# Hybrid decoder layer on eight cores: weights stored in DRAM as the images of their buffers instead of as matrices

## The chip, the cores and the metric

The kernel runs on all 8 cores of one Trainium2 chip, each core on its own share of the tokens, with no traffic between them. The metric is the device time in microseconds of the slowest core, median of the runs shown. Cores 0 to 3 lie on one die, 4 to 7 on the other.

## What is computed

One layer of a hybrid decoder, for 4 prompts of 2048 tokens and 128 sample tokens. The model width is 2048, the MLP width 8192. Cut to what matters here:

```
proj = rmsnorm(x) @ w_in                        # w_in 2048 x 5136
qkv (3072 columns), gate (1024), a, b (8 + 8), u (1024) = split(proj)
o_a  = gated delta rule over heads of 128 (chunked; causal conv and silu on qkv first)
o_b  = causal pooling of u, then w_pool (4 x 256 x 256)
x    = x + rmsnorm(concat(o_a, o_b) @ w_out)    # w_out 2048 x 2048
ff   = square(relu(rmsnorm(x) @ w_up)) @ w_down # w_up 2048 x 8192, w_down 8192 x 2048
x    = x + rmsnorm(ff)
```

All inputs and weights are f32 in DRAM. The matmuls run on bf16 weights.

## The kernel before

Each core computes 1024 prompt tokens and 16 sample tokens ("main", 1040 tokens). Since the delta rule carries a state, a core also computes the 1024 tokens ahead of its own ("pre"), but of those only k, v and what the state needs.

**Stages, in order of time.** Norm and transpose of the pre tokens (x tiles of 128 tokens are loaded by SP, two buffers `xt`); projection of the pre tokens; eight chunks of the delta rule; norm of the main tokens; projection of the main tokens, gate and pooling; eight more chunks; the sample tokens' recurrence; the output projection; a norm; the MLP in eight groups G of 1024 hidden columns; the last norm and the stores.

**Weight units.** Every weight matmul takes its weights from two buffers `wbuf` of 128 partitions x 4096 bf16. A unit is 256 columns of `w_in`, `w_out` or `w_up` (all 2048 rows: 16 row blocks of 128, so 16 x 256 values for each partition), or 1024 rows x 256 columns of `w_down` (8 x 256 values for each partition). There are 140 units: 36 of `w_in`, 8 of `w_out`, and eight times 4 of `w_up` followed by 8 of `w_down`. GpSimd's queue loads them in that order. The load of unit i waits (`mm`) until TensorE is done with unit i - 2, so that one load at most runs ahead of the unit that is computed. The DMA converts f32 to bf16 on its way. TensorE waits for a unit's load (`w_d`) at its first matmul, in `feat` (L395, features on the partitions) or `tok` (L408, tokens on the partitions).

**Units of very different length.** In the pre stage the q columns and the u columns are wanted for the last 16 tokens alone: four units at the stage's start and four at its end have 32 matmuls of 16 columns each (the "halo" units). Between them stand eight full units of k and v. In the MLP a `w_up` unit has 64 matmuls of 512 columns and 32 of 16, a `w_down` unit 72 of 256. Where group G ends and G + 1 begins, a `w_up` unit is loaded while the last `w_down` unit is computed ("a group boundary" below; there are seven).

**Other traffic.** SP's queue carries everything else: x tiles (`xload`, L1478), the stores of the conv's results (`proj`, L1488; their buffers `fo` alternate, so a store has to land before the second conv after it writes, L755 to L760), and the loads for a chunk (`chunk_loads`, L1497 and L1498), of which the first ones wait until all those stores have landed. The conv itself is VectorE work (L791 and L795, three steps).

Of the kernel before, what the change touches and what calls it, by code (L numbers as in the profile page):

```python
# [11 lines left out]
D = 2048  # L12
NIN = 5136
# [145 lines left out]
def build_program():  # L159
    nc = bass.Bass("TRN2", target_bir_lowering=False)  # L160
    dt_in = lambda n, s: nc.dram_tensor(n, s, F32, kind="ExternalInput")
# [2 lines left out]
    st_gdn = dt_in("st_gdn", [TS, 8, 128, 128])  # L164
    st_conv = dt_in("st_conv", [TS * 3, 3072])
    st_pool = dt_in("st_pool", [TS * 15, 1024])
    w_in = dt_in("w_in", [D, NIN])
    w_pool = dt_in("w_pool", [4, 256, 256])
    w_out = dt_in("w_out", [D, D])
    w_up = dt_in("w_up", [D, 4 * D])  # L170
    w_down = dt_in("w_down", [4 * D, D])
    rows_bc = dt_in("rows_bc", [128, RB])
    nrm_post = dt_in("nrm_post", [2, 128, D])
    pvec_d = dt_in("pvec", [128, PV])
# [17 lines left out]
    with ExitStack() as st:  # L192
# [18 lines left out]
        wbuf = [sb("wbuf%d" % i, [128, 16 * 256], BF16) for i in H2]  # L211
        wab = sb("wab", [128, 16, 16], BF16)
# [93 lines left out]
        w_d = [sem("w_d0"), sem("w_d1")]  # L306
        w_c = sem("w_c")
# [52 lines left out]
        def _(e):  # L360
# [51 lines left out]
            def chunk(ci):  # L412
# [30 lines left out]
                for hh in H2:  # L443
                    if ci:
                        e.wait_ge(ga[hh], A(ci - 1, "oaT" if ci > 8 else "Sbf"))
                        e.wait_ge(gd[hh], V(ci - 1, "oab" if ci > 8 else "S2"))
                    _, th = bank(hh)
                    for h4 in range(4):
                        h = hh * 4 + h4
                        e.transpose(out=th[:, h4 * 128:(h4 + 1) * 128], in_=kt[:, h, :], identity=identb[:])  # L450
                        ins = e.transpose(out=th[:, 512 + h4 * 128:512 + (h4 + 1) * 128], in_=vt[:, h, :], identity=identb[:])
                    ins.then_inc(gp[hh], 1)
# [14 lines left out]
                for hh in H2:  # L467
                    e.wait_ge(ga[hh], A(ci, "km"))
                    e.wait_ge(gd[hh], V(ci, "L0"))
                    _, th = bank(hh)  # L470
                    for h4 in range(4):
                        ins = e.transpose(out=th[:, h4 * 128:(h4 + 1) * 128], in_=Lm[0][:, hh * 4 + h4, :], identity=identb[:])
                    ins.then_inc(gp[hh], 1)
# [91 lines left out]
                if main:  # L565
                    for hh in H2:
                        e.wait_ge(gd[hh], V(ci, "oab"))
                        _, th = bank(hh)
                        for h4 in range(4):
                            ins = e.transpose(out=th[:, h4 * 128:(h4 + 1) * 128], in_=oab[:, hh * 4 + h4, :], identity=identb[:])  # L570
                        ins.then_inc(gp[hh], 1)
# [864 lines left out]
        @block.gpsimd  # L1436
        def _(e):
            def aff(t, pattern, cm, op, fill, k):
                e.wait_ge(c_pool, k)
                e.affine_select(out=t[:], in_=t[:], pattern=pattern, compare_op=op, fill=fill, base=0, channel_multiplier=cm).then_inc(c_pool, 1)  # L1440

            e.memset(identf[:], 1.0).then_inc(c_pool, 1)
            e.memset(utri[:], 1.0).then_inc(c_pool, 1)
            e.memset(lstr[:], 1.0).then_inc(c_pool, 1)
            e.memset(negs[:], 0.0).then_inc(c_pool, 1)
            e.memset(negi[:], 0.0).then_inc(c_pool, 1)
            e.memset(onesf[:], 1.0).then_inc(c_pool, 1)
            e.memset(onesb[:], 1.0).then_inc(c_pool, 1)
            e.memset(epst[:], EPS).then_inc(c_pool, 1)
            aff(identf, [[-1, 128]], 1, ALU.is_equal, 0.0, 1)  # L1450
            aff(utri, [[1, 128]], -1, ALU.is_ge, 0.0, 2)
            aff(lstr, [[-1, 128]], 1, ALU.is_gt, 0.0, 3)
            aff(negs, [[-1, 128]], 1, ALU.is_gt, NEG, 4)
            aff(negi, [[1, 128]], -1, ALU.is_ge, NEG, 5)
            e.dma_start(out=wab[:], in_=w_in.ap()[:, 4096:4112].rearrange("(k p) n -> p k n", p=128)).then_inc(w_c, 16)
            e.dma_start(out=wpl[:], in_=w_pool.ap().rearrange("g (c p) d -> p g c d", p=128)).then_inc(w_c, 16)
            for i, u in enumerate(UNITS):
                if i >= 2:
                    e.wait_ge(mm, UNITS[i - 2]["end"])
                if u["kind"] == "w_down":  # L1460
                    G, n8 = u["c0"]
                    e.dma_start(out=wbuf[i % 2][:, 0:2048].rearrange("p (k n) -> p k n", k=8),  # L1462
                                in_=w_down.ap()[G * 1024:(G + 1) * 1024, n8 * 256:(n8 + 1) * 256].rearrange("(k p) n -> p k n", p=128)).then_inc(w_d[i % 2], 16)
                else:
                    src = {"w_in": w_in, "w_out": w_out, "w_up": w_up}[u["kind"]]
                    e.dma_start(out=wbuf[i % 2][:, :].rearrange("p (k n) -> p k n", k=16),  # L1466
                                in_=src.ap()[:, u["c0"]:u["c0"] + 256].rearrange("(k p) n -> p k n", p=128)).then_inc(w_d[i % 2], 16)


        @block.sync  # L1470
# [156 lines left out]
def _prep(inputs):  # L1627
    f = lambda k: np.ascontiguousarray(np.asarray(inputs[k], dtype=np.float32))
    xp = f("x_prompt"); xs = f("x_sample")
    conv_w = f("conv_w")[0]  # L1630
    pvec = np.zeros((128, PV), np.float32)
    pvec[:, PV_CONV:PV_CONV + 96] = conv_w.reshape(4, 24, 128).transpose(2, 1, 0).reshape(128, 96)
    pvec[:, PV_PREMIX:PV_PREMIX + 16] = f("norm_pre_mix")[0].reshape(16, 128).T
    pvec[:, PV_PREMLP:PV_PREMLP + 16] = f("norm_pre_mlp")[0].reshape(16, 128).T
    pvec[:, PV_PSCALE:PV_PSCALE + 8] = f("pool_scale")[0].reshape(8, 128).T
    pvec[:, PV_GDNOUT] = f("norm_gdn_out")[0]
    nrm_post = np.stack([np.broadcast_to(f("norm_post_mix")[0], (128, D)), np.broadcast_to(f("norm_post_mlp")[0], (128, D))]).copy()
    shared = dict(w_in=f("w_in")[0], w_pool=f("w_pool")[0], w_out=f("w_out")[0], w_up=f("w_up")[0], w_down=f("w_down")[0],
                  pvec=pvec, nrm_post=nrm_post)
    maps = []  # L1640
    for c in range(8):
        b, s = c // 2, c % 2
        xall = np.zeros((NT, D), np.float32)
        if s == 1:
            xall[0:TP] = xp[b, 0:TP]
        xall[TP:2 * TP] = xp[b, s * TP:(s + 1) * TP]
        xall[2 * TP:] = xs[c * TS:(c + 1) * TS, 0]
        rows = np.zeros((RB,), np.float32)
        rows[RB_GDNOUT:RB_GDNOUT + 128] = f("norm_gdn_out")[0]
        rows[RB_ALOG:RB_ALOG + 8] = f("a_log")[0]  # L1650
        rows[RB_DT:RB_DT + 8] = f("dt_bias")[0]
        for g in range(4):
            pos = s * TP + np.arange(16)
            rows[RB_INVC + g * 16:RB_INVC + (g + 1) * 16] = 1.0 / np.minimum(pos + 1, 2 << g)
        m = dict(shared)
        m.update(xall=xall, rows_bc=np.broadcast_to(rows, (128, RB)).copy(),
                 st_gdn=f("state_gdn")[0, c * TS:(c + 1) * TS], st_conv=f("state_conv")[0, c * TS:(c + 1) * TS].reshape(TS * 3, 3072),
                 st_pool=f("state_pool")[0, c * TS:(c + 1) * TS].reshape(TS * 15, 1024))
        maps.append(m)
    return maps  # L1660
# [31 lines left out]
```

## Time and profile before

| | |
|---|---|
| median of 3 runs | 3098.39 us (3096.8 to 3100.09) |
| the profiled execution: its own time | 3097.1 us |
| the profiled execution: span of its slowest core | 3095.4 us (core 4; the others 3074.2 to 3091.1) |
| granted TensorE clock, mean | 0.842 |
| TensorE busy (matmuls) | 2209.0 us, 71% |
| weight loads (software queue) | 226528 packets, 113.85 MB written, 30.7% of 16 DMA engines |
| all other DMA (hardware queue) | 108025 packets, 115.96 MB, 12.8% |
| HBM read | 300.43 MB |

Times are of the slowest core's profile. The span is some 1.7 us less than the execution's own time. A packet in the DMA rows is one contiguous run that one of the core's 16 DMA engines moves. Its share is the time that the packets took, over 16 engines and the stretch; since packets of one engine overlap a little, it can be over 100%. MB are those written.

### The profile page before, as it was taken

The page shows a single profiled execution, that of the slowest core. Times are in us where ns is not written, and L with a number is a line of the kernel's source. Part 1 is how long each engine was busy: PE and PEld are TensorE (multiplying, and loading weights), DVE is VectorE, ACT ScalarE, POOL GpSimd, SP SyncE. Part 2 cuts the span into 40 slices and gives each one's busy share as a digit, 9 for nine tenths or more (in the row PEclk, how much of TensorE's full clock was granted, in tenths as well). Part 3 has the DMA queues.
Part 4 walks back from the last instruction along what each step waited for, and adds up shares of the span by engine and source line. Part 5 has one row for each costly group of instructions (what it writes and reads, how often), then busy time and mean ns, then how long its engine had stood idle before and what let it go on. Part 6 is the DMA issues. An engine that isn't in the chain of part 4 may idle for free.

```text
span 3095.4 us, 49023 instructions; the slowest of 8 cores (3074.2 to 3095.4 us)
## 1 busy us (share of the span) xinstructions
PE 2209.0 (71%) x18182; PEld 1569.1 (51%) x18182; DVE 1335.4 (43%) x2672; ACT 814.3 (26%) x1837; POOL 147.4 (5%) x159
## 2 busy tenths in 40 slices
PE   2684666589886465655571971699999999999980
PEld 2334555444552354554471861374766757567570
DVE  4584555678714355555424015231322313223145
ACT  3363444456521234444300123201010010100102
POOL 0100000000000000000000000000000000000000
PEclk9996787689997577777655985799999999999995
DMA  6775001236653300100247454355545465455536
GB/s 146 99 115 81 15 15 35 84 61 103 98 89 51 81 18 19 34 18 18 54 123 217 85 82 156 79 58 66 69 59 72 58 72 70 55 69 62 69 48 207
DMA packets 334783, 232.93 MB, mean 75 GB/s; under 512 B 60084, under 2 KB 316404, under 8 KB 327974
## 3 DMA queue, kind: packets, MB, share of 16 engines
q0 software_dynamic: 226528, 113.85, 30.7%
q1 hardware_dynamic: 108025, 115.96, 12.8%
q8 instruction: 151, 2.47, 0.3%
q14 instruction: 79, 0.65, 0.1%
HBM read 300.43 MB, written 44.50 MB: 111 GB/s over the span
## 4 chain that ended last, share of the span: by engine, by line
PE 53%; DVE 18%; DMA 13%; issue 8%; ACT 7%; DVEq 1%; SPq 0%; ACTq 0%; POOLq 0%
PE pb L408 20%; PE pb L395 18%; DVE arena L795 3%; DMA wbuf<-w_up 3%; PE pb L504 2%; PE pb L679 2%; DVE arena L904 2%; PE pb L458 2%; DMA xt<-xall 2%; DMA xt<-y_mid 2%; PE pb L459 1%; DVE arena L760 1%; DVE arena L1000 1%; PE pb L505 1%; PE pb L487 1%
## 5 line engine op out<-in xcount | busy, mean ns | idle before, releaser
L395 PE MATMUL pb<-hT,wbuf 128*128 128x512 bf16 (+1 forms) x5376 | 849.5, 316 | 97.7 <-DMA wbuf<-w_in 54.8
L395 PEld LDWEIGHTS pb<-hT,wbuf 128*128 128x128 bf16 x5376 | 404.2, 99 | 546.9 <-issue 139.4
L408 PE MATMUL pb<-wbuf,arena 128*128 128x256 bf16 (+1 forms) x5760 | 647.4, 274 | 45.8 <-DMA arena<-sc_mixT 33.3
L408 PEld LDWEIGHTS pb<-wbuf,arena 128*128 128x128 bf16 (+1 forms) x5760 | 548.2, 97 | 143.4 <-issue 75.9
L1430 ACT ACTIVATE arena<-pb 128x512 bf16<-128x512 f32 (+1 forms) x192 | 81.2, 457 | 903.3 <-PE pb L395 903.3
L1155 DVE TENSOR_TENSOR arena<-arena,pb 128x256 f32<-128x256 f32 (+1 forms) x504 | 211.5, 420 | 248.6 <-PE pb L408 248.4
L1142 DVE TENSOR_TENSOR arena<-arena 128x512 bf16<-128x512 bf16 (+1 forms) x192 | 59.5, 337 | 462.0 <-ACT arena L1430 462.0
L795 DVE SCALAR_TENSOR_TENSOR arena<-arena,pvec_sb 128x512 f32<-128x512 f32 x240 | 180.3, 751 | 25.7 <-DVE arena L795 0.9
L904 DVE CAST arena<-pb 128x512 bf16<-128x512 f32 x192 | 124.8, 685 | 56.1 <-PE pb L487 55.5
L504 PE MATMUL pb<-arena 128*128 128x128 bf16 x768 | 108.6, 222 | 46.3 <-DVE arena L904 45.2
L504 PEld LDWEIGHTS pb<-arena 128*128 128x128 bf16 x768 | 74.4, 99 | 69.9 <-issue 59.9
L505 PE MATMUL pb<-arena,identb 128*128 128x128 bf16 x768 | 108.7, 223 | 0.0
L1286 ACT ACTIVATE arena<-pb 128x512 bf16<-128x512 f32 x160 | 86.8, 595 | 73.1 <-PE pb L494 72.0
L371 PE MATMUL pb<-identb,xb 128*128 128x128 bf16 (+1 forms) x208 | 23.0, 299 | 106.4 <-DVE xb L729 56.4
L458 PE MATMUL pb<-lstr,arena 128*128 128x128 f32 x256 | 74.2, 387 | 16.4 <-DVE arena L872 16.4
L1466 POOL DMA_DIRECT2D wbuf<-w_in x36 | 41.1, 1144 | 892.3 <-PE pb L395 821.3
L1462 POOL DMA_DIRECT2D wbuf<-w_down x64 | 55.9, 874 | 575.2 <-PE pb L408 357.3
L371 PE MATMUL pb<-identb,arena 128*128 128x128 bf16 (+1 forms) x208 | 23.0, 299 | 82.8 <-DVE arena L1134 63.0
L994 DVE TENSOR_SCALAR st1h<-st1h 128x1 f32<-128x1 f32 (+1 forms) x18 | 2.7, 153 | 183.7 <-ACT xb L1345 183.7
L1415 ACT ACTIVATE arena<-pb 128x256 f32<-128x256 f32 (+1 forms) x72 | 27.5, 382 | 201.7 <-PE pb L408 201.7
L1200 ACT ACTIVATE arena<-arena 128x512 f32<-128x512 f32 x80 | 50.4, 630 | 107.8 <-DVE arena L795 107.7
L487 PE MATMUL pb<-arena 128*128 128x128 bf16 x768 | 63.4, 223 | 20.0 <-DVE arena L895 20.0
(258 smaller groups left out, 2717.9 us busy)
## 6 DMA issues: line engine op xcount, KB each, us to landing
wbuf<-w_in POOLq DMA_DIRECT2D x36, 1024.0 KB, 11.7
wbuf<-w_up POOLq DMA_DIRECT2D x32, 1024.0 KB, 11.2
wbuf<-w_down POOLq DMA_DIRECT2D x64, 512.0 KB, 5.8
xt<-xall SPq DMA_DIRECT2D x24, 1024.0 KB, 6.9
wbuf<-w_out POOLq DMA_DIRECT2D x8, 1024.0 KB, 9.0
o_gdn_s<-arena SPq DMA_DIRECT2D x4, 2048.0 KB, 10.5
y_mid<-arena SPq DMA_DIRECT2D x8, 1024.0 KB, 4.8
xt<-y_mid SPq DMA_DIRECT2D x8, 1024.0 KB, 6.6
```

The source lines that it names most:

```text
L395: ins = e.matmul(out=pb[b % 8][:, 0:s["n"]], lhsT=wbuf[s["unit"] % 2][:, kc * 256 + s["j"] * 128:kc * 256 + (s["j"] + 1) * 128], rhs=hT[:, ...
L408: ins = e.matmul(out=pb[b % 8][0:r, 0:256], lhsT=src[:, kc, s["t"] * 128:s["t"] * 128 + r], rhs=wbuf[s["unit"] % 2][:, kc * 256:(kc + 1) * ...
L458: e.matmul(out=o, lhsT=GU[:, hh * 4 + h4, :], rhs=lstr[:], start=True, stop=False)
L487: ins = e.matmul(out=t[:, h4 * 128:(h4 + 1) * 128], lhsT=LTm[c][:, h, :], rhs=Lm[c][:, h, :], start=True, stop=True)
L504: e.matmul(out=o, lhsT=Lm[nx][:, h, :], rhs=Tt[c][:, h, :], start=True, stop=False)
L505: ins = e.matmul(out=o, lhsT=identb[:], rhs=Tt[c][:, h, :], start=False, stop=True)
L679: ins = e.matmul(out=pb[2 + q][:, n_ * 2:n_ * 2 + 2], lhsT=SS[q % 2][:, n_, :], rhs=kq2[:, h, q * 4 + tl, :], start=True, stop=True)
L795: e.scalar_tensor_tensor(out=ac[:, 0:n], in0=rw[:, jj:jj + n], scalar=cw(jj), in1=ac[:, 0:n], op0=ALU.mult, op1=ALU.add).then_inc(p_dv, 1)
L904: e.tensor_copy(out=Lm[nx][:, hs, :], in_=v4(t)).then_inc(gd[hh], 1)
L1155: e.tensor_tensor(out=dv, in0=dv, in1=pb[s["bank"] % 8][0:r, 0:256], op=ALU.add).then_inc(f_dn, 1)
L1286: e.activation(out=LTm[nx][:, hs, :], in_=v4(t), func=AF.Copy).then_inc(ga[hh], 1)
L1430: e.activation(out=upT[s["G"] % 2][:, s["fc"], s["c0"]:s["c0"] + s["n"]], in_=pb[s["bank"] % 8][:, 0:s["n"]], func=AF.Relu).then_inc(f_re, 1)
```

## The change

The host lays the weights out anew, outside the timed program. `w_units` [60, 128, 4096] holds the units of `w_in`, `w_out` and `w_up`, and `w_dunits` [64, 128, 2048] those of `w_down`, each unit as the image of its buffer: the values of one partition lie side by side. A unit's load then reads 16 KB (8 KB for `w_down`) of f32 in one run for each of 128 partitions, where it read 16 (8) runs of 1 KB for each. The 16 columns of a and b become `w_abc` [128, 16, 16], one run of 1 KB for each partition instead of 16 of 64 B. `w_pool` stays as it was. The bytes moved, the number of DMA instructions, their order, queues and waits, and all other engines' instructions are the same.

```diff
-    w_in = dt_in("w_in", [D, NIN])
+    w_abc = dt_in("w_abc", [128, 16, 16])
+    w_units = dt_in("w_units", [60, 128, 4096])
     w_pool = dt_in("w_pool", [4, 256, 256])
-    w_out = dt_in("w_out", [D, D])
-    w_up = dt_in("w_up", [D, 4 * D])
-    w_down = dt_in("w_down", [4 * D, D])
+    w_dunits = dt_in("w_dunits", [64, 128, 2048])
...
-            e.dma_start(out=wab[:], in_=w_in.ap()[:, 4096:4112].rearrange("(k p) n -> p k n", p=128)).then_inc(w_c, 16)
+            e.dma_start(out=wab[:], in_=w_abc.ap()).then_inc(w_c, 16)
...
-                    e.dma_start(out=wbuf[i % 2][:, 0:2048].rearrange("p (k n) -> p k n", k=8),
-                                in_=w_down.ap()[G * 1024:(G + 1) * 1024, n8 * 256:(n8 + 1) * 256].rearrange("(k p) n -> p k n", p=128)).then_inc(w_d[i % 2], 16)
+                    e.dma_start(out=wbuf[i % 2][:, 0:2048], in_=w_dunits.ap()[G * 8 + n8]).then_inc(w_d[i % 2], 16)
                 else:
-                    src = {"w_in": w_in, "w_out": w_out, "w_up": w_up}[u["kind"]]
-                    e.dma_start(out=wbuf[i % 2][:, :].rearrange("p (k n) -> p k n", k=16),
-                                in_=src.ap()[:, u["c0"]:u["c0"] + 256].rearrange("(k p) n -> p k n", p=128)).then_inc(w_d[i % 2], 16)
+                    first = {"w_in": 0, "w_out": 20, "w_up": 28}[u["kind"]]
+                    e.dma_start(out=wbuf[i % 2][:, :], in_=w_units.ap()[first + u["c0"] // 256]).then_inc(w_d[i % 2], 16)
...
+    cols = lambda w: w.reshape(16, 128, -1, 256).transpose(2, 1, 0, 3).reshape(-1, 128, 4096)
+    w_units = np.concatenate([cols(w_in[:, 0:4096]), cols(w_in[:, 4112:5136]), cols(f("w_out")[0]), cols(f("w_up")[0])])
+    w_dunits = f("w_down")[0].reshape(8, 8, 128, 8, 256).transpose(0, 3, 2, 1, 4).reshape(64, 128, 2048)
```

GpSimd's rows before, from the constants' loads to the first group of the MLP. The numbers behind a name are the shape: partitions, then the dimensions of a run's pattern.

```order
-L1455 DMA wab<-w_in 128x16x16
-L1456 DMA wpl<-w_pool 128x8x256
-L1466 DMA wbuf<-w_in 128x16x256 x36
-L1466 DMA wbuf<-w_out 128x16x256 x8
-L1466 DMA wbuf<-w_up 128x16x256 x4
-L1462 DMA wbuf<-w_down 128x8x256 x8
```

The same place in the changed kernel:

```order
+L1454 DMA wab<-w_abc 128x256
+L1455 DMA wpl<-w_pool 128x8x256
+L1464 DMA wbuf<-w_units 128x4096 x48
+L1461 DMA wbuf<-w_dunits 128x2048 x8
+L1464 DMA wbuf<-w_units 128x4096 x4
```

Nothing moved: the 48 loads ahead of the first `w_down` units are the 36, 8 and 4 of before, and only the shape of a load is another (one run of 4096 values for a partition instead of 16 of 256). On the other engines nothing but the line numbers differs, which are one or two less.

## Rows read from the trace of the kernel before

**Rows 1.** Page, busy time: engine, us (share of the span), instructions
```profile
PE 2209.0 (71%) x18182; PEld 1569.1 (51%) x18182; DVE 1335.4 (43%) x2672; ACT 814.3 (26%) x1837; POOL 147.4 (5%) x159
```
**Rows 2.** Waits of PE, whole span: us in total, times, longest
```profile
PE pb L395 <- DMA wbuf<-w_in: 54.8, 6, 14.0
PE pb L395 <- DMA wbuf<-w_up: 31.9, 7, 6.2
```
**Rows 3.** Chain of waits, 0 to 60 us: start, us, what
```profile
14.10 12.00 DMA xt<-xall
...
30.55 10.21 DMA xt<-xall
...
45.22 5.99 DMA xt<-xall
```
**Rows 4.** Timelines of POOL and PE, 75 to 130 us: start, us, what, idle before
```profile
77.27 2.29 POOL L1466 DMA_DIRECT2D wbuf<-w_in  x2 [69.49 <-PE pb L395]
...
90.76 1.00 PE L395 MATMUL pb<-hT,wbuf 128*128 128x16 bf16 x32 [13.18 <-DMA wbuf<-w_in]
97.79 1.00 PE L395 MATMUL pb<-hT,wbuf 128*128 128x16 bf16 x32 [6.03 <-DMA wbuf<-w_in]
106.22 24.11 PE L395 MATMUL pb<-hT,wbuf 128*128 128x512 bf16 x104 [7.43 <-DMA wbuf<-w_in]
```
**Rows 5.** Chain of waits, 106 to 242 us, by line
```profile
by line: DVE arena L795 37.1%; issue 19.9%; DVE arena L760 15.1%; DVE arena L791 10.1%; PE pb L395 6.3%; DVE hk L779 1.8%; DVE halo_c L782 1.7%; DVE arena L776 1.6%; DVEq L794 1.4%; ACT arena L1200 0.9%; ACT arena L1216 0.9%; DVEq L777 0.5%
```
**Rows 6.** Chain of waits, 225 to 266 us
```profile
242.26 6.40 DMA sc_vT<-arena
...
249.16 14.33 DMA arena<-sc_vT
```
**Rows 7.** Timeline of PE, 195 to 262 us
```profile
259.29 0.56 PE L423 MATMUL pb<-gb,utri 128*128 128x8 f32 x2 [8.89 <-DMA arena<-sc_kT]
```
**Rows 8.** Timelines of PE and POOL at the first group boundary
```profile
2082.89 9.10 PE L408 MATMUL pb<-wbuf,arena 128*16 128x256 bf16 x80
2097.42 27.91 PE L395 MATMUL pb<-hT,wbuf 128*128 128x512 bf16 x159 [5.42 <-DMA wbuf<-w_up]
...
2084.47 1.14 POOL L1466 DMA_DIRECT2D wbuf<-w_up  x1 [7.19 <-PE pb L408]
```
**Rows 9.** Stretches behind boundary waits: busy (x) by engine, PEclk, DMA share, GB/s
```profile
2097.42:2102.70 5.28, 5.28 (x13) 1.92 (x14) 0.00 (x0) 0.00 (x0) 0.00 (x0) 0.50 1.20 152
...
2489.81:2495.80 5.99, 5.99 (x28) 2.71 (x29) 0.42 (x1) 0.60 (x1) 0.00 (x0) 1.00 1.21 140
...
2884.93:2888.00 3.07, 3.07 (x8) 1.08 (x9) 0.00 (x0) 0.00 (x0) 0.00 (x0) 0.54 1.25 146
```
**Rows 10.** DMA, 1821 to 1830 us (one w_up load): packets, MB, share
```profile
q0 software_dynamic: 2064, 1.05, 92.6%
```
**Rows 11.** DMA, 48 to 50 us (one x tile, 8 KB packets)
```profile
q1 hardware_dynamic: 97, 0.79, 97.3%
```
**Rows 12.** DMA, 300 to 340 us (a chunk's loads, 256 B packets)
```profile
q1 hardware_dynamic: 2080, 0.52, 6.1%
```
**Rows 13.** Page, DMA queues: the core's instruction fetches (16 KB packets)
```profile
q8 instruction: 151, 2.47, 0.3%
```
**Rows 14.** Page, costliest groups: the issue of a load on GpSimd
```profile
L1466 POOL DMA_DIRECT2D wbuf<-w_in x36 | 41.1, 1144 | 892.3 <-PE pb L395 821.3
L1462 POOL DMA_DIRECT2D wbuf<-w_down x64 | 55.9, 874 | 575.2 <-PE pb L408 357.3
```
**Rows 15.** DMA, 1739.56 to 1751.56 us, from one w_out issue: 40 slices; landing
```profile
DMA  0000005999999999999999999993011100000000
...
wbuf<-w_out POOLq DMA_DIRECT2D x1, 1024.0 KB, 10.1
```
**Rows 16.** DMA, 106 to 218 us: conv stores, count, KB each, us to landing
```profile
sc_kT<-arena SPq DMA_DIRECT2D x16, 128.0 KB, 4.2
```
**Rows 17.** Timeline of PE, 2470 to 2500 us
```profile
2489.81 10.49 PE L395 MATMUL pb<-hT,wbuf 128*128 128x512 bf16 x62 [2.76 <-DMA wbuf<-w_up]
```

More of the change, by code:

```diff
@@ L1637, in _prep @@
     nrm_post = np.stack([np.broadcast_to(f("norm_post_mix")[0], (128, D)), np.broadcast_to(f("norm_post_mlp")[0], (128, D))]).copy()
-    shared = dict(w_in=f("w_in")[0], w_pool=f("w_pool")[0], w_out=f("w_out")[0], w_up=f("w_up")[0], w_down=f("w_down")[0],
+    w_in = f("w_in")[0]
+    cols = lambda w: w.reshape(16, 128, -1, 256).transpose(2, 1, 0, 3).reshape(-1, 128, 4096)
+    w_units = np.concatenate([cols(w_in[:, 0:4096]), cols(w_in[:, 4112:5136]), cols(f("w_out")[0]), cols(f("w_up")[0])])
+    w_dunits = f("w_down")[0].reshape(8, 8, 128, 8, 256).transpose(0, 3, 2, 1, 4).reshape(64, 128, 2048)
+    w_abc = w_in[:, 4096:4112].reshape(16, 128, 16).transpose(1, 0, 2)
+    shared = dict(w_abc=np.ascontiguousarray(w_abc), w_units=w_units, w_dunits=np.ascontiguousarray(w_dunits), w_pool=f("w_pool")[0],
                   pvec=pvec, nrm_post=nrm_post)
```

## The prediction, made before the changed kernel ran

> **What bounds the kernel now.** I read the busy times first: TensorE is busy 71% of the span, more than any other engine [rows 1], so what TensorE waits for is what a weight load can cost. The list of waits of PE comes next. The reader is to see there that TensorE waits for weights 13 times in all, never in the steady run of a stage: 6 times for `w_in`, 54.8 us, and 7 times for `w_up`, 31.9 us [rows 2]. The timelines say where. The 7 are the group boundaries: the load is issued at 2084.47, the last `w_down` unit ends at 2082.89 + 9.10 = 2091.99, and the first `w_up` matmul starts at 2097.42, 12.95 us after the issue [rows 8]. The 6 are the halo units, whose 1.00 us of matmuls hides nothing: three at the start of the pre stage, 13.18, 6.03 and 7.43 us [rows 4], and three at its end, the other 28.2 us. Then the chain of waits, to see which of these lie on the path. From 106 to 242 us it runs through VectorE's conv (L795, L760 and L791 together 62%) [rows 5], so the three waits at the start are on the path (the conv begins with the first full unit), and the three at its end are not: there the chain goes from the last conv to its store, 6.40 us, and the chunk's load, 14.33 us [rows 6], while TensorE waits beside it. In the first 60 us the chain is the x tiles: one that is loaded beside the first weights takes 12.00 and 10.21 us, one without them 5.99 us [rows 3]. So weight loads cost time in four places: the start (by contention), the first halo units, the step to the first chunk (by contention again), and the seven boundaries.
>
> **How long a load takes, now and then.** From packets and share of a stretch I get the time of a packet. A weight packet (1 KB read, 512 B written): 0.926 x 16 x 9 us / 2064 = 64.6 ns [rows 10]. A plain packet of 8 KB: 0.973 x 16 x 2 us / 97 = 321 ns [rows 11]. A plain one of 256 B: 0.061 x 16 x 40 us / 2080 = 18.8 ns [rows 12]. The two plain ones give 0.038 ns for a byte, so a plain packet of 1 KB would take 48 ns, and the weight packet's other 16 ns I count as a fixed cost of the converting queue. I choose to let the time go by the bytes read, since the two figures then differ by a small constant. One run of 16 KB: 18.8 + 16 + 0.038 x 16128 = 649 ns, and 8 of them on each engine 5.2 us, against 128 x 64.6 ns = 8.3 us. A `w_down` run of 8 KB: 337 ns, 8 of them 2.7 us.
>
> The row fixes the read rate that both cores of a pair get together no better than for a short stretch, so I take 5.6 us. The Trainium skill (HBM Reference, Access) says that with both cores of a pair streaming each gets about 358 GB/s; 2.1 MB read would then take 5.9 us, and the sum would be some 3 us smaller. No row here shows both cores of a pair reading at that rate for long.
>
> Bounds for the run of 16 KB. Below: the slope alone, 0.038 x 16384 x 8 = 5.0 us. Above: the only packets of 16 KB in the trace, the instruction fetches, took 0.003 x 16 x 3095.4 us / 151 = 0.98 us each [rows 13]; 8 of them are 7.9 us, nearly today's time. I take the value near the low end, since 8 KB reads of a tensor in the same DRAM are the nearer kin.
>
> Around the packets: the first one starts some 1.8 us after the issue (six empty slices of 0.3 us), and the load lands up to 1 or 2 us after the last [rows 15]. An issue of 2048 runs takes 1144 ns, of 1024 runs 874 ns [rows 14], so 128 runs cost 270 x 1.875 = 506 ns less. Taken together, from the issue to the first matmul: 1.3 + 5.6 + 1.2 = 8.1 us. I add 0.5 us at a boundary and 0.7 us in the pre stage, an estimate for the other load and the stores on the engines: 8.6 and 8.8 us, where it is 12.95 [rows 8] and 90.76 - 77.27 = 13.5 us [rows 4] now.
>
> **The change part by part**, in the order of size.
>
> Group boundaries. From the issue to the end of the last `w_down` unit are 7.5 us (2091.99 - 2084.47) [rows 8]. With 8.6 us to the first matmul a wait of 1.1 us is left, seven times 7.7 us, against 31.9 us: **24 us** off. Bounds: with 5.0 us of packets a wait of 0.5 us, 28 us off; with 7.9 us a wait of 3.4 us, 8 us off. What is late next at a boundary is nothing: the following `w_up` load has a unit of over 13 us to hide in.
>
> The clock behind the boundaries. After the wait TensorE runs at a granted 0.50 for 5.28 us; summed over the seven stretches (length times what is missing from full clock) it loses 13.8 us. One of the seven lost nothing: clock 1.00 [rows 9], behind a wait of 2.76 us [rows 17], the shortest of the seven. Waits of 1.1 us should lose nothing: **13 us**. Bounds: 0 where the waits stay at 4 us and more, 13.8.
>
> First halo units. Now: two loads issued from 77.27 us on, matmuls at 90.76, 97.79 and 106.22 [rows 4]. Then: 77.3 + 8.8 = 86.1; the second load's packets follow the first's, 5.4 us later, 91.5; the third is issued 1.6 us after 86.1 and its packets wait for the second's, so it is there at some 96.9: **9 us** earlier, all of it on the path, as the conv starts with that unit. Bounds 4 and 11.
>
> Step to the first chunk. The last store (6.40 us) and the load behind it share the engines with the halo units' weights; a like store takes 4.2 us [rows 16]. TensorE's first chunk matmul comes at 259.29 [rows 7], 17.0 us after that store's issue, and the chain's load lands at 263.5. The units' loads end some 5 us earlier each, so the store saves 2 us and the loads part of their 14.33 us, but the last unit's load still overlaps them. I take **8 us**; bounds 0 (the collision only moves) and 11.
>
> Start. The x tiles of 12.00 and 10.21 us would take 5.99 us each without weights beside them, 10.2 us at most to gain. The two first loads need 2 x 3 us less, the `wab` load's 2048 tiny runs go. But a packet of an x tile then takes turns with one of 649 instead of 65 ns, so the first of the two tiles gains next to nothing. I take **4 us**, bounds -4 and 10.
>
> Against it: conv stores. A store has 8 packets on each engine; beside a weight load each may wait for one of 649 ns, 8 x 0.65 = 5.2 us at worst, so that it lands after 9 us instead of 4.2 [rows 16]. The buffer is wanted again two convs later, some 8 us. Now and then VectorE, which is on the path there, will wait: **-1 us**, bounds 0 and -14 (1.7 us for each of eight units).
>
> The other 127 of the 140 loads are hidden already, each behind the unit ahead of it, and stay so.
>
> Sum: 24 + 13 + 9 + 8 + 4 - 1 = 57 us. The profiled execution took 3097.1 us, so 3040 us; the median of the runs is 1.3 us above it, so **3041 us**. What this measurement can tell from no change is about 0.2%, 6 us.
>
> **The rivals.**
> A, packets of 16 KB are slow (0.98 us, as the fetches). Boundaries 8 us, of the clock 2, halo units 3, start and chunk 3: 16 us, **3082 us**. For it speaks the one row that has the size [rows 13]; against it that the 8 KB row lies on the line of the small ones.
> B, a run of 1 KB is already long enough, and the engines' time for a unit stays. Left is the shorter issue, 0.5 us seven times at the boundaries and three times at the halo units, some 5 us: **3093 us**. The trace speaks against it: 64.6 ns for 1 KB, 321 ns for 8 KB [rows 10, 11]. The Trainium skill (DMA: Bandwidth & Descriptors, Specifications) gives 512 B as the least transfer for line rate, which the kernel meets before the change; by that rule this rival would be the forecast.
> C, slower: long packets block the short ones of SP's queue. If a 16 KB packet takes 0.98 us, a conv store beside a load takes 4.2 + 7.8 = 12 us, 4 us more than the 8 us it has, for eight units 32 us on the conv's path; the x tiles lose 8 us, the first chunk 4 us; gained are only the 13 us of boundaries and halo units. **3130 us**. It decides from the point where a store beside a load takes over some 10 us. Against it: even then the store must meet the load fully each time, and the loads take up less than half of that stage.
> D, more than forecast: packets at 5.0 us, the start and the chunk fully free of collisions: 28 + 14 + 11 + 11 + 9 = 73, and 4 us of small gaps between units: **3020 us**.
>
> **Chances.** Forecast (3030 to 3055) 0.58; A 0.17; D 0.12; B 0.07; C 0.06. The range must reach to D below and most of the way to A above: 3016 to 3072 us; of A, B and C most stays outside. Faster by over 0.2%: forecast, A, D and a little of B, 0.90. Within 0.2%: most of B, 0.05. Slower: C, 0.05.
>
> **What would show it.** Packets of the software queue: 8 for each engine and load, near 650 ns (A: near 980). Waits of PE for `w_up`: near 8 us in all and none over 2.5 (A: 24); for `w_in` at the start 19 instead of 27 us. Granted clock 1.00 behind every boundary. The first full unit's matmul at some 92 to 97 us instead of 106.22. The chain between the last conv and the first chunk shorter by 8 us. No wait of VectorE's L760 for a store. Wrong I would be if the packets' time goes by something else than bytes read, or if the stores come late in the conv's stretch.

## The result, and the profile after

The changed kernel takes 3067.55 us (median of 15 runs), the kernel before 3100.14 us beside it; the ratio is 0.9912, 95% interval 0.9883 to 0.994. By the ratio that is 27 us or 0.9% faster (18 to 36 us), where 57 us were forecast; the two medians lie 32.6 us apart, inside the same interval.

The page's lines for the changed kernel. The weight packets are a tenth in number and take 21.6% of the engines' time instead of 30.7%, the same bytes; an issue of a `w_in`, `w_out` or `w_up` unit on GpSimd takes 533 ns instead of 1144 [rows 14].

```profile
PE 2193.8 (72%) x18076; PEld 1568.5 (51%) x18182; DVE 1334.4 (44%) x2672; ACT 814.3 (27%) x1837; POOL 78.3 (3%) x159
...
q0 software_dynamic: 21344, 113.85, 21.6%
...
L1464 POOL DMA_DIRECT2D wbuf<-w_units x76 | 40.4, 533 | 2288.2 <-PE pb L394 1282.4
```

In the profiled execution the slowest core is now core 0, so stages are best compared over all cores. Each entry is the median over the eight cores of a stage's length in us, from the first matmul of one stage to that of the next, in the timelines of TensorE ("MLP": from the first `w_up` matmul to the last of `w_down`). The experiments below stand in the same table. The profile of e6 is of an execution in which the cores of one die ran longer at a lower granted clock (0.82 to 0.83 against 0.85), so its slowest core is left out, and its time is given below by the ratio of the undisturbed runs.

```
kernel                     start  halo  pre   to chunk 0  main proj  gate   MLP     slowest core
before                     75.4   28.1  143.1    13.1      180.3     72.7  1045.1     3095.4
changed                    75.5   24.8  139.0    16.8      184.7     75.6  1006.2     3066.5
e1  w_in as matrix         75.3   30.0  143.8    10.8      180.3     72.7  1005.0     3055.2
e2  only w_in as image     77.0   25.1  138.6    16.3      183.7     77.0  1043.0     3110.5
e3  one block, 1 KB runs   75.9   29.1  142.6    15.0      180.6     74.4  1024.0     3077.2
e4  runs of 4 KB           74.9   25.5  138.9    13.7      180.3     74.5  1006.4     3050.5
e5  four store buffers     76.0   24.7  138.7    15.3      179.3     76.9  1005.7     3051.8
e6  e4, start held         64.3   24.8  139.0    13.7      180.1     75.2  1008.0       -
e7  e4, chunk 0 held       74.1   25.5  138.8     5.2      180.6     74.6  1007.0     3044.2
e8  e4 + e5 + e6 + e7      65.3   24.9  138.2     3.8      180.2     75.3  1008.6     3030.0
e9  e8, runs of 16 KB      63.8   24.9  138.0     4.6      179.4     76.4  1007.4     3031.7
e10 e8, w_out to w_down    64.0   24.9  138.8     4.1      180.2     75.2  1006.6     3031.8
    as images
```

"start" runs to the first projection matmul, "halo" to the first full unit, "pre" to the last halo matmul, "to chunk 0" to the first chunk's first matmul. The MLP gives 38.9 us, the halo units 3.3. The way from the first full unit to the first chunk stays (156.2 and 155.8 us), the start stays, and 7.3 us are lost in the main projection and the gate stage. All other work together, chunks, output projection and norms, differs by some 2 us.

**The boundaries, as forecast.** Waits of PE for weights on core 4 (the slowest core of before), 2060 to 2970 us, then the timeline at the first boundary and the stretches behind two of them:

```profile
PE pb L394 <- DMA wbuf<-w_units: 6.5, 3, 2.3
PE pb L407 <- DMA wbuf<-w_dunits: 1.4, 1, 1.4
```
```profile
2049.81 41.03 PE L407 MATMUL pb<-wbuf,arena 128*16 128x256 bf16 x365
2093.15 27.06 PE L394 MATMUL pb<-hT,wbuf 128*128 128x512 bf16 x167 [2.31 <-DMA wbuf<-w_units]
```
```profile
2093.15:2098.00 4.85, 4.85 (x23) 2.25 (x24) 0.43 (x1) 0.60 (x1) 0.00 (x0) 1.00 0.88 181
2219.83:2225.00 5.17, 5.17 (x17) 2.03 (x18) 0.00 (x0) 0.00 (x0) 0.00 (x0) 0.67 0.86 179
```

The reader is to see 6.5 us of waits for `w_up`, in three of the seven places, where there were 31.9 us in seven [rows 2, 8], and a clock that is mostly kept: of the seven stretches behind the boundaries six have a granted clock of 1.00. The other fell to 0.67, behind a wait of 2.19 us, although a wait of 2.76 us had cost nothing before [rows 9, 17]. One `w_down` load, hidden before, is waited for once, 1.4 us.

**The stores, not as forecast.** Waits of VectorE for the conv's stores, on core 0 of the changed kernel, and its timeline on core 4 at the end of the pre stage:

```profile
DVE arena L759 <- DMA sc_vT<-arena: 18.0, 7, 4.8
DVE arena L759 <- DMA sc_kT<-arena: 8.5, 5, 2.1
DVE arena L759 <- DMA sc_qT<-arena: 6.5, 3, 2.5
```
```profile
234.09 0.69 DVE L759 TENSOR_TENSOR arena<-arena 128x512 bf16<-128x512 f32 x1 [6.58 <-DMA sc_vT<-arena]
...
241.05 0.69 DVE L759 TENSOR_TENSOR arena<-arena 128x512 bf16<-128x512 f32 x1 [2.89 <-DMA sc_vT<-arena]
...
246.73 0.69 DVE L759 TENSOR_TENSOR arena<-arena 128x512 bf16<-128x512 f32 x1 [1.62 <-DMA sc_vT<-arena]
...
249.63 0.69 DVE L759 TENSOR_TENSOR arena<-arena 128x512 bf16<-128x512 f32 x1 [2.21 <-DMA sc_vT<-arena]
```

L759 (L760 before) is the conv's last step, which writes the store's buffer. The eight cores wait 15 to 33 us there, in the kernel before 0.4 to 6.6 us (core 4, before; then its last conv step of the pre stage):

```profile
DVE arena L760 <- DMA sc_vT<-arena: 0.4, 1, 0.4
```
```profile
241.49 0.69 DVE L760 TENSOR_TENSOR arena<-arena 128x512 bf16<-128x512 f32 x1 [1.79 <-ACT arena L1204]
```

So the last conv step of the pre stage ends at 250.32 us on core 4 instead of 242.18. Counted from the first full unit it ends 149.8 us after it instead of 136.8 (medians of the eight cores): the late stores make the conv of that stage 13 us longer. The first chunk comes at nearly its old time all the same, since it now follows the last conv step by 5.2 us and not by 18.2.

The chain of waits on core 4 of the changed kernel, 0 to 60 us and 225 to 275 us:

```profile
17.37 19.79 DMA xt<-xall
...
41.61 5.19 DMA xt<-xall
51.26 5.19 DMA xt<-xall
```
```profile
224.30 16.65 DMA sc_vT<-arena
...
241.81 7.72 DMA sc_vT<-arena
250.39 4.08 DMA sc_vT<-arena
254.56 3.23 DMA arena<-sc_kT
```

An x tile that meets the first weights now takes 19.79 us instead of 12.00 [rows 3]; the tiles behind it gain what it loses. One conv store took 16.65 us. Of the 256 stores of k and v in the pre stages of the eight cores 30 took over 10 us to land, the longest 17.3, while the longest of the kernel before took 8.8; half of them landed within 3.6 us (before 4.6). All 30 were issued from 113 us behind the first full unit on, where the loads of the last halo units follow one another; ahead of that no store took more than 9.2 us. At the end of the pre stage the chunk's load is quick (3.23 us instead of a link of 14.33 us [rows 6]), but it is issued only at 254.56, since the stores ahead of it are late.

**The halo units, a third of the forecast.** GpSimd on core 4, the first of the two loads, then PE, 75 to 130 us and 195 to 275 us:

```profile
78.18 0.54 POOL L1464 DMA_DIRECT2D wbuf<-w_units  x1 [72.21 <-PE pb L394]
```
```profile
88.57 1.00 PE L394 MATMUL pb<-hT,wbuf 128*128 128x16 bf16 x32 [10.07 <-DMA wbuf<-w_units]
96.22 1.00 PE L394 MATMUL pb<-hT,wbuf 128*128 128x16 bf16 x32 [6.65 <-DMA wbuf<-w_units]
102.26 27.99 PE L394 MATMUL pb<-hT,wbuf 128*128 128x512 bf16 x116 [5.05 <-DMA wbuf<-w_units]
```
```profile
257.92 0.56 PE L422 MATMUL pb<-gb,utri 128*128 128x8 f32 x2 [14.03 <-DMA arena<-sc_kT]
```

102.26 answers to 106.22 [rows 4], 257.92 to 259.29 [rows 7]: of the 4 us gained at the first full unit 1.4 are left at the first chunk.

**The packets.** The changed kernel's core 4, 2717.5 to 2725.5 us, one `w_up` load:

```profile
DMA  0999800541595595597597597597594000000000
...
q0 software_dynamic: 144, 1.05, 75.2%
```

16 of the 144 packets are of 4 bytes and not of the weights, so a packet of 16 KB takes 0.752 x 16 x 8 us / 128 = 752 ns. 649 ns were forecast, and 980 ns by rival A.

### The profile page after: what moved, and what is told of

Read it like the earlier page. It is cut to its first block, busy times and chain, and to the rows that moved or that the text cites. A ratio compares the mean times of both kernels' runs of the same rounds, so it can differ in the third digit from the quotient of the medians.

```text
span 3066.5 us, 48917 instructions; the slowest of 8 cores (3040.4 to 3066.5 us)
## 1 busy us (share of the span) xinstructions
PE 2193.8 (72%) x18076; PEld 1568.5 (51%) x18182; DVE 1334.4 (44%) x2672; ACT 814.3 (27%) x1837; POOL 78.3 (3%) x159
## 3 DMA queue, kind: packets, MB, share of 16 engines
q0 software_dynamic: 21344, 113.85, 21.6%
## 4 chain that ended last, share of the span: by engine, by line
PE 53%; DVE 17%; DMA 14%; issue 7%; ACT 7%; DVEq 1%; SPq 0%; ACTq 0%; POOLq 0%
PE pb L407 21%; PE pb L394 17%; DVE arena L794 3%; DMA sc_vT<-arena 2%; PE pb L503 2%; DMA xt<-xall 2%; DMA wbuf<-w_units 2%; PE pb L678 2%; DVE arena L903 2%; PE pb L457 2%; DMA xt<-y_mid 2%; PE pb L458 1%; PE pb L504 1%; DMA sc_kT<-arena 1%; DVE arena L999 1%
## 5 line engine op out<-in xcount | busy, mean ns | idle before, releaser
L394 PE MATMUL pb<-hT,wbuf 128*128 128x512 bf16 (+1 forms) x5274 | 832.1, 312 | 85.1 <-DMA wbuf<-w_units 36.0
L794 DVE SCALAR_TENSOR_TENSOR arena<-arena,pvec_sb 128x512 f32<-128x512 f32 x240 | 180.3, 751 | 25.8 <-DVE arena L794 0.9
L1464 POOL DMA_DIRECT2D wbuf<-w_units x76 | 40.4, 533 | 2288.2 <-PE pb L394 1282.4
L407 PE MATMUL pb<-wbuf,hT 128*128 128x256 bf16 (+1 forms) x576 | 69.6, 285 | 10.4 <-ACT arena L1368 4.8
## 6 DMA issues: line engine op xcount, KB each, us to landing
wbuf<-w_units POOLq DMA_DIRECT2D x76, 1024.0 KB, 8.6
xt<-xall SPq DMA_DIRECT2D x24, 1024.0 KB, 6.9
y_mid<-arena SPq DMA_DIRECT2D x8, 1024.0 KB, 4.8
xt<-y_mid SPq DMA_DIRECT2D x8, 1024.0 KB, 6.6
y_main<-arena SPq DMA_DIRECT2D x8, 1024.0 KB, 8.8
```

Source lines behind the costliest of these rows:

```text
L394: ins = e.matmul(out=pb[b % 8][:, 0:s["n"]], lhsT=wbuf[s["unit"] % 2][:, kc * 256 + s["j"] * 128:kc * 256 + (s["j"] + 1) * 128], rhs=hT[:, ...
L407: ins = e.matmul(out=pb[b % 8][0:r, 0:256], lhsT=src[:, kc, s["t"] * 128:s["t"] * 128 + r], rhs=wbuf[s["unit"] % 2][:, kc * 256:(kc + 1) * ...
L794: e.scalar_tensor_tensor(out=ac[:, 0:n], in0=rw[:, jj:jj + n], scalar=cw(jj), in1=ac[:, 0:n], op0=ALU.mult, op1=ALU.add).then_inc(p_dv, 1)
```

## The experiments

**e1: only w_in stays a matrix.**

```diff
+                    if u["kind"] == "w_in":
+                        e.dma_start(out=wbuf[i % 2][:, :].rearrange("p (k n) -> p k n", k=16),
+                                    in_=w_in.ap()[:, u["c0"]:u["c0"] + 256].rearrange("(k p) n -> p k n", p=128)).then_inc(w_d[i % 2], 16)
+                    else:
...
```

> w_out, w_up and w_down as images, w_in loaded from the matrix in runs of 1 KB as before. Theory L (the change gains in the MLP through shorter loads, and loses in the two conv stretches because a conv store takes turns with weight packets of 16 KB and lands late): the MLP keeps its 39 us, VectorE's L760 waits for no store, the main projection up to the second chunks takes the time of before (7 us less than in the changed kernel), the pre stage takes the time of before. Some 3060 us, ratio to before 0.987, no slower than the changed kernel. Rival B2 (the loss in the main projection is from something else, such as chance between executions or the DRAM placement of the tensors): the main projection stays 7 us longer than before, 3067 us.

Measured: 3057.74 us, ratio 0.9856 (0.9832 to 0.988). (`w_out` and `w_up` are loaded as in the changed kernel.) The MLP keeps its gain (1005.0 us), VectorE waits 1.4 to 3.9 us for conv stores on each core (0.4 to 6.6 before, none expected), main projection and gate stage take exactly the time of before (180.3 and 72.7 us), and the waits for `w_in` are nearly those of before (54.8 us [rows 2]):

```profile
PE pb L395 <- DMA wbuf<-w_in: 56.4, 6, 14.3
PE pb L395 <- DMA wbuf<-w_units: 4.8, 4, 1.4
```

This kernel is faster than the changed one (its interval lies below 0.9883 to 0.994), so beside the other half the change of `w_in` is a loss, and the 7 us lost in the main stages come from it.

**e2: only w_in becomes an image** (the other half of e1's edit).

> Only w_in (and its 16 columns of a and b) as images, w_out, w_up and w_down from the matrices. Theory L: nothing gained in the MLP, waits of PE for w_up near 32 us; in the pre stage and the main projection the gains of the halo units and the losses of the late stores, together a loss of 0 to 8 us: 3100 to 3108 us, ratio 1.000 to 1.003. Rival B2 expects the pre stage's gain of 4 to 9 us alone, ratio 0.997 to 0.999.

Measured: 3113.23 us (the median of all its executions), ratio 1.0019 (0.999 to 1.0047). It has nearly the changed kernel's pre stage, main projection and gate stage (138.6, 183.7, 77.0 us), and nearly the MLP of before (1043.0). The halves add up: no gain here (by itself no change that its interval tells), all the gain in e1.

**e3: one block of DRAM for a unit, but runs of 1 KB.** The unit is stored row block by row block.

```diff
-    w_units = dt_in("w_units", [60, 128, 4096])
+    w_units = dt_in("w_units", [60, 16, 128, 256])
...
-                    e.dma_start(out=wbuf[i % 2][:, :], in_=w_units.ap()[first + u["c0"] // 256]).then_inc(w_d[i % 2], 16)
+                    e.dma_start(out=wbuf[i % 2][:, :].rearrange("p (c n) -> p c n", c=16),
+                                in_=w_units.ap()[first + u["c0"] // 256].rearrange("c p n -> p c n")).then_inc(w_d[i % 2], 16)
```

(`w_dunits` in the same way, [64, 8, 128, 256].)

> Each unit lies in one contiguous block of DRAM, but row block by row block, so that a partition's runs are 1 KB as before: the same packets as before, without the matrices' row pitch. Theory L in its first part (the time of a load goes by the length of its runs): packets stay near 60 to 65 ns, a load of a w_up unit takes near 7 to 8 us of packets, waits for w_up at boundaries 15 to 30 us, no late stores; 3075 to 3095 us. Rival P (it is the matrices' row pitch that slows the w_up loads, and contiguity cures it): the waits at the boundaries fall to those of the changed kernel, some 10 us, and the MLP gains its 39 us: 3060 us.

Measured: 3080.16 us, ratio 0.993 (0.9907 to 0.9953), in the middle. TensorE's waits for `w_up` on core 4, 2050 to 2990 us:

```profile
PE pb L394 <- DMA wbuf<-w_units: 16.5, 7, 2.9
```

They are half of 31.9 us. The landings of `w_up` loads in the MLP (2090 or 2095 us to its end, core 4) say why; before, e3, the changed kernel:

```profile
wbuf<-w_up POOLq DMA_DIRECT2D x27, 1024.0 KB, 11.3
```
```profile
wbuf<-w_units POOLq DMA_DIRECT2D x26, 1024.0 KB, 10.0
```
```profile
wbuf<-w_units POOLq DMA_DIRECT2D x26, 1024.0 KB, 8.2
```

Of the 3.1 us that a load got shorter, 1.3 come from where the bytes lie, with packets of the same size, and 1.8 from the longer runs (0.6 of it the shorter issue). The MLP's gain divides likewise: 21.1 us here, 38.9 with both. VectorE waits 2 to 6 us for conv stores, as before, and the pre stage and the main projection stay.

**e4: runs of 4 KB.** As e3 with [60, 4, 128, 1024] and [64, 2, 128, 1024].

> Units in four pieces: runs of 4 KB (read) for a partition, four for each w_in, w_out and w_up unit and two for each w_down unit. From 60 ns at 1 KB, 390 ns at 8 KB and 740 ns at 16 KB a packet of 4 KB should take near 210 ns, 32 of them 6.7 us, as against 5.9 us for 8 of 16 KB. Theory L: the MLP gains nearly what the changed kernel gains (35 to 39 us), a store of 8 packets waits at most 8 x 0.2 us, so no wait of L760 for a store, and the main projection takes the time of before: 3053 to 3060 us, faster than the changed kernel. Rival B2: as the changed kernel, 3067 us.

Measured: 3055.64 us, ratio 0.9864 (0.9823 to 0.9905). The MLP gains 38.7 us, the main projection is back at 180.3 us, and on core 4 VectorE waits for stores

```profile
DVE arena L759 <- DMA sc_vT<-arena: 3.8, 2, 2.6
DVE arena L759 <- DMA sc_qT<-arena: 0.6, 1, 0.6
DVE arena L759 <- DMA sc_kT<-arena: 0.2, 1, 0.2
```

4.6 us instead of 18.4; over all cores it is 4 to 10 us instead of 15 to 33, where I had expected none. A quarter of the length costs the loads nothing that the MLP shows, and no store of the pre stage takes over 8.9 us. By the ratios alone e4 is not clear of the changed kernel (0.9883 to 0.994); its stages are what shows the gain. 1.8 us of the gate stage's loss stay, which the theory does not tell.

The start stays too (74.9 us), and the x tiles beside the first weights take, in the chain of core 4,

```profile
13.81 12.40 DMA xt<-xall
...
30.67 8.88 DMA xt<-xall
```

that is 21.3 us for two tiles, against 22.2 in the kernel before and 25.0 in the changed one.

**e5: the changed kernel with four store buffers.**

```diff
-                if s["v"] >= 2:
-                    e.wait_ge(fo_d[j], 16 * (s["v"] // 2))
-                e.tensor_tensor(out=fo[j][:, 0:n],
...
+                if s["v"] >= 4:
+                    e.wait_ge(fo_d[s["v"] % 4], 16 * (s["v"] // 4))
+                e.tensor_tensor(out=fo[s["v"] % 4][:, 0:n],
...
```

> The changed kernel (runs of 16 KB), and the conv's results in four alternating buffers instead of two, so that a store may land four convs later. Theory L: the stores are as late as in the changed kernel (8 to 12 us beside a load), but VectorE's L760 no longer waits for them: 20 to 33 us of waits go to under 5 us; from the first full unit to the first chunk 8 to 12 us shorter than the changed kernel, the main projection 4 us shorter; 3050 to 3057 us. Rival (the stores' lateness was not what cost the time, VectorE only waited where it had slack): no difference, 3067 us.

Measured: 3053.22 us, ratio 0.9858 (0.984 to 0.9876), 14 us less than the changed kernel with the same packets. VectorE waits for a store on four cores once or twice, on the others never; the main projection takes 179.3 us. So the waits of L759 did cost the time. They cost more on the slowest core than on the others: between the two profiled executions the slowest core gains 14.7 us (3066.5 to 3051.8), the median of the cores 4.8 us (3050.0 to 3045.2). The way to the first chunk hardly shortened, 154.0 us, where I had expected 8 to 12 us less: VectorE is done 13 us earlier (136.8 us after the first full unit, as in the kernel before), but the chunk's load waits until the last stores have landed, and these share the engines with the loads of the halo units and of the two units behind them (a store takes up to 20.1 us). VectorE's last conv step and TensorE's wait for the load, on core 4:

```profile
233.62 0.69 DVE L759 TENSOR_TENSOR arena<-arena 128x512 bf16<-128x512 f32 x1 [1.79 <-ACT arena L1203]
```

```profile
PE pb L422 <- DMA arena<-sc_kT: 16.0, 1, 16.0
```

**e6: e4, with w_pool and the first two units issued late.**

```diff
+            e.wait_ge(n_xb, 6)
             e.dma_start(out=wpl[:], ...
```

> Runs of 4 KB, and GpSimd issues w_pool and the first two units only when six x tiles are normed. Theory S (the start is slowed by weights and x tiles in flight together, and the change did not shorten it since a tile's packets took turns with long ones): x tiles take 6 us each, the first projection matmul comes 8 to 10 us earlier (75.5 to 66 us), 3047 us. Rival: the first units land too late, nothing gained, 3056 us.

Measured: ratio 0.9812 (0.9793 to 0.9832). The start takes 64.3 us instead of 74.9; of the stages behind it none differs by more than 1.6 us from e4. In the chain of e8, which has the same hold, a tile takes

```profile
13.28 4.89 DMA xt<-xall
...
26.93 5.28 DMA xt<-xall
```

**e7: e4, with the unit behind the pre stage issued after chunk 0's loads.**

```diff
+                if i == 16:
+                    e.wait_ge(k_d[0], 16)
+                    e.wait_ge(v_d[0], 16)
```

> Runs of 4 KB, and GpSimd issues the unit after the pre stage (needed some 370 us later) only when the first chunk's k and v have landed. Theory H (the step to the first chunk is long because that load and the one after it share the engines with the chunk's loads): the step from the last halo unit to the first chunk shortens from 13.7 to 5 to 9 us, 3048 to 3052 us. Rival: only the halo units' own loads and the late last store count, under 2 us gained.

Measured: 3043.53 us, ratio 0.9828 (0.9812 to 0.9844). The step takes 5.2 us instead of 13.7, and TensorE's wait on core 4 is

```profile
PE pb L422 <- DMA arena<-sc_kT: 5.3, 1, 5.3
```

instead of 14.8 us in e4. The chain of core 4 in e4, then in e7, shows the last store and the chunk's load:

```profile
236.34 7.74 DMA sc_vT<-arena
244.16 7.00 DMA arena<-sc_kT
```
```profile
242.09 1.84 DMA sc_vT<-arena
244.01 3.19 DMA arena<-sc_kT
```

The two units that are not needed for some 380 us had taken the engines from the store and the load that all waited for.

**e8: all together.**

> Runs of 4 KB, four store buffers, and both holds. If the three theories hold and add up: 3055 less 9 (start), less 5 (first chunk), less 4 (stores), some 3037 us, ratio to before 0.980. If the start's and the first chunk's gains overlap with others: 3045 us.

Measured: 3029.61 us, ratio 0.9784 (0.9768 to 0.9799): 70 us faster than before, 38 us faster than the changed kernel. The gains add up, to somewhat more than the 3037 us expected.

**e9: e8 with the changed kernel's runs of 16 KB.**

> The changed kernel's runs of 16 KB with four store buffers and both holds. Theory L (the long packets cost time only through what they make wait: stores, the first chunk's loads, the x tiles): with all three waits taken away it is as fast as the same kernel with runs of 4 KB, 3030 us, within 4 us. Rival (long packets cost something else as well, in the gate stage for one): 3035 us or more.

Measured: 3033.5 us, ratio 0.9782 (0.9768 to 0.9797), not to be told from e8. Where nothing urgent meets the long packets, they cost nothing that this measurement tells (0.15% either way).

**e10: w_in in runs of 4 KB, the rest as images.**

> Four store buffers, both holds, w_in in runs of 4 KB, w_out, w_up and w_down as images with runs of 16 and 8 KB. In the MLP nothing else moves, so the longest runs should do best there: 36.5 us gained in the MLP with 4 KB, 39 with images, so 3027 us. If the two are alike: 3030 us.

Measured: 3033.83 us, ratio 0.9797 (0.9775 to 0.982). 3027 us were expected. The 2 us gained in the MLP (1006.6 against 1008.6 us) do not show in the whole.

## Why the prediction was wrong

The forecast had five gains and one loss, 57 us in sum. The mechanism of its largest term held, two terms came to nothing, and the one loss was far larger than priced. By the table, term by term:

- **Boundaries and clock, 24 + 13 = 37 us: right, 38.9 us.** The load's time was better than today's by less than I took: packets of 752 ns and not 649, 6.0 us of them in the load shown instead of 5.6. It sufficed, since the waits that are left lie below 2.5 us. But a part of the reason was wrong. I put the whole gain down to the length of the runs; e3 shows that with the same packets of 1 KB, stored in one block, 21 of the 39 us come. What the row of 64.6 ns [rows 10] held was partly the matrix's layout in DRAM, and I had no row to tell. That the sum of this term came out all the same is in part luck.
- **First halo units, 9 us: right in kind, 3.3 us.** The term's size failed: issue to first matmul is 10.4 us on core 4 (78.18 to 88.57), not 8.8, and the two loads behind it take 13.7 us (88.57 to 102.26) where I had 10.8 and the kernel before 15.5.
- **Start, 4 us: nothing.** I had named a reason why it might give little (a tile's packets take turns with long ones), and the first tile took 19.79 us. But that is not the whole reason: with runs of 4 KB that tile took 12.40 us, the next one 8.88, and the start was 74.9 us, as long as before. What failed is the step from shorter weight loads to shorter tiles: with runs of 1, 4 and 16 KB the start is 75.4, 74.9 and 75.5 us. e6 shows that it is worth 10 us if the weights are kept out of the tiles' way.
- **Step to the first chunk, 8 us: nothing.** This step failed outright. The step itself got 3.7 us longer, and the pre stage 4.1 us shorter ahead of it, by its last halo units (24.4 us of waits on core 4 instead of 28.2). I had written that the units' loads end earlier and so get out of the way. They did, but then the next loads come earlier too: the two units behind the pre stage are issued at 237.85 and 244.44 us on core 4 (before at 243.65 and 250.94), and fall on the late last stores, which the chunk's load has to wait for. In e5 VectorE's waits are gone and the chunk still comes no earlier than 154.0 us after the first full unit; holding back the two units gives 8.5 us (e7).
- **Conv stores, -1 us: this is the step that cost most.** The bound was -14; the eight cores wait 15 to 33 us. The price of one store, 9 us at worst beside a unit's load, held where full units are computed (9.2 us at most). It failed at the end of the stage, where the loads of the halo units follow one behind the other: there 30 stores took over 10 us, up to 17.3, VectorE waited for them one after another, and its last conv step came 13 us later. The prediction had this stretch as a gain alone (the step to the first chunk) and no term for its stores. Why a store takes 17 us there, when eight packets of 752 ns are 6.0 us, no run separates. And I looked at the pre stage alone; 4.4 us were lost in the main projection. e5 takes just these waits away and gives 14 us back, e4 shortens the packets and gives 12. The 2.9 us of the gate stage are not of this kind: in e5 and e9 they stay.

Rival C was this mechanism, and it was there at 752 ns already, half grown; for a slower kernel the boundaries' gain would have had to go as well. The prediction treated it as all or nothing, and gave the forecast its gains and none of C's losses. Rival A was refuted in its result (the MLP gained in full), B too: with each unit in one block, runs of 16 KB took 17.8 us less in the MLP than runs of 1 KB (1006.2 against 1024.0 us, e3). The stages' medians over cores sum to 37 us, yet 27 were measured. In the profiled executions the reason is that the time is that of the slowest core: cores 0 to 7 of the changed kernel end between 3040 and 3066 us, and the last, core 0, is one whose stores met the loads worst (33.0 us of waits at L759, 11 us more in the pre stage and 5 us more in the main projection than the others' median). In the other executions another core is the last, and over all of them the slowest core is no further behind the median core than before (some 12 us in both kernels), so why not more of the 37 us arrives stays open in part.

On the rate: I took 5.6 us of packets for 2.1 MB read, with the 358 GB/s for each core of a pair that the Trainium skill (HBM Reference, in its section Specifications (TRN2) and not Access, as the prediction has it) gives beside it in a sentence. 0.75 us x 8 is 6.0 us, some 350 GB/s, in the best stretches of the MLP. The trace comes near that figure, though it does not show whether the other core of the pair was reading then, and the estimate by it (5.9 us) would have been the better term.

Two things are open. The halo units' loads, which all cores issue at nearly the same moment, gain less by long runs than a load of the MLP does (6.8 us a load on core 4, from the first halo matmul to the first full unit, instead of 7.7; in the MLP a landing went from 11.3 to 8.2); that the two cores of a pair then compete would fit, but no run here separates them. And 2 to 4 us in the gate stage are lost in every version with `w_in` in one block. Late stores of the gate were not tried as the cause, and long packets alone are not it: in e3, with packets of 1 KB, 1.7 us are lost.

## What to carry to other kernels

A longer run made a bulk load cheaper and its packets longer, and short transfers of another queue landed late beside them: count the short ones on the critical path and their slack before the bulk load is laid out, and choose the shortest run that reaches the rate (4 KB here, of the 1, 4 and 16 KB tried). A load that is issued as early as possible is not free: hold it back until what is urgent has landed. Price a contention rival by degrees, not as all or nothing, and on the core where it is worst.

## What the runs showed of the hardware

A converting packet (f32 to bf16) took 65 ns for 1 KB read and 752 ns for 16 KB. GpSimd's issue took 1144 ns for 2048 runs, 874 ns for 1024 and 533 ns for 128. A contiguous block of DRAM alone, with packets of the same size, shortened a `w_up` load from 11.3 to 10.0 us; the matrix's rows are 32 KB long. Transfers of the hardware queue landed late beside packets of 16 KB: an x tile, 8 packets of 8 KB for each engine, took 19.79 us beside two such loads, 12.00 us beside loads in packets of 1 KB (12.40 us beside packets of 4 KB), and 5.2 us without; a conv store of 128 KB took up to 17.3 us, where it took 9.3 at most beside packets of 1 KB (e1; before 8.8) and 8.9 beside those of 4 KB (e4).
